# Group B's attention with the exponentials as the stationary operand and the row sums from a column of ones

### What is the reference?

```python
def attend(q, k, v):
    # q (B, Hq, Lq, dh), k/v (B, Hkv, Lk, dh), dh = 128
    ...
    s = jnp.einsum('bkgqd,bkld->bkgql', qi, k).astype(jnp.float32) * scale
    p = jax.nn.softmax(s, axis=-1).astype(v.dtype)
    return jnp.einsum('bkgql,bkld->bkgqd', p, v)
...
    qb = rope_2d(rms_norm(qb, g_qnorm[l]))
    kb = rope_2d(rms_norm(kb, g_knorm[l]))
    kb_all = jnp.concatenate([cache_b_k[:, l], kb], axis=2)
    vb_all = jnp.concatenate([cache_b_v[:, l], vb], axis=2)
    ob = attend(qb, kb_all, vb_all)
    o = jnp.concatenate([merge_heads(oa), merge_heads(ob)], axis=-1) @ w_out[l]
```

### What was edited?

The product with the values is turned over. For each 128 queries the exponentials are the stationary operand, and the moving one is the values of the block of keys with a column of ones behind them: 129 columns. The output then lies as queries x head dimension, with the row sum in column 128; two blocks of queries share a bank. VectorE takes the reciprocal of one number per query and multiplies, into a bf16 buffer, and TensorE turns the result back (`b_T`, one transpose for each 128 queries), three steps after the unit's last product in the latent part and one step after it in the context part. The turned result is copied out by ScalarE in the latent part and by VectorE in the context part. ScalarE's logarithm and exponential for the sums, in the context part, are gone. The plan's cost of a product goes from 0.44 to 0.22, a turn counts 0.22, and the totals 106 and 28 stay. The values in SBUF get rows of 130 elements per head.

```diff
@@ -495,20 +495,26 @@
         per = 10 if g else 1
         ns = len(steps)
         use = [()]
-        for i in range(ns + 2):
+        lag = 3 if g else 1
+        for i in range(ns + 2 + lag):
             if i < ns:
                 h, s, c = steps[i]
                 b = sbanks[i % len(sbanks)]
                 p.add("b_s", g, i, h, s, c, b, p.bank((b,), (("b_e", (g, i)),)))
                 yield 0.22
-            if i >= 2:
+            if 0 <= i - 2 - lag and steps[i - 2 - lag][2] == per - 1:
+                h, s, c = steps[i - 2 - lag]
+                u = (i - 2 - lag) // per
+                p.add("b_T", g, h, s, ozb[u % len(ozb)][0], u)
+                yield 0.22
+            if 0 <= i - 2 < ns:
                 h, s, c = steps[i - 2]
                 u = (i - 2) // per
                 ob, zb = ozb[u % len(ozb)]
                 if c == 0:
-                    use[0] = p.bank((ob, zb), (("ot_B", (g, u)),))
-                p.add("b_o", g, i - 2, h, s, c, ob, zb, use[0], u, c == per - 1)
-                yield 0.44
+                    use[0] = p.bank((ob, zb) if g else (ob,), (("ot_B", (g, u)),))
+                p.add("b_o", g, i - 2, h, s, c, ob, zb, use[0], u, p.newstat(4) if c == per - 1 else -1)
+                yield 0.22
 
     def final(g):
         for t in (7, 4, 5, 6, 0, 1, 2, 3):
@@ -795,6 +801,10 @@
 
         def stat(i, n=1):
             return stats[:, i:i + n]
+
+        def vB(c):
+
+            return vBs[:, c, :, :] if c < 9 else vB9[:, :, :]
 
         ropeR = mf(138, 512).rearrange("p (z t d) -> p z t d", z=2, t=8)
         hT = mb(H_AT, 16384).rearrange("p (c t) -> p c t", c=16)
@@ -1148,7 +1158,7 @@
                                  start=True, stop=True)
                 m.then_inc(*by("b_full", (g, i)))
 
-            def b_o(g, i, h, s, c, ob, zb, u, un, end):
+            def b_o(g, i, h, s, c, ob, zb, u, un, st):
                 if c == 0:
                     for o in u:
                         q.wait_ge(*to(*o))
@@ -1161,10 +1171,16 @@
                 every = (c,) if g else (0, 1)
                 last = 9 if g else 1
                 for a, cc in enumerate(every):
-                    e.matmul(out=bank(ob)[:, 0:n], lhsT=vB[:, chunk(g, s, cc)[1], h // 4, :], rhs=pt[:, a * n:(a + 1) * n], start=cc == 0, stop=cc == last)
-                for a, cc in enumerate(every):
-                    m = e.matmul(out=bank(zb)[:, 0:n], lhsT=onesb[:, :], rhs=pt[:, a * n:(a + 1) * n], start=cc == 0, stop=cc == last)
+                    for qb in range(n // 128):
+                        m = e.matmul(out=bank((ob, zb)[qb // 2])[:, (qb % 2) * 256:(qb % 2) * 256 + 129], lhsT=pt[:, a * n + qb * 128:a * n + (qb + 1) * 128],
+                                     rhs=vB(chunk(g, s, cc)[1])[:, h // 4, 0:129], start=cc == 0 and qb % 2 == 0, stop=cc == last and qb % 2 == 1)
                 m.then_inc(*by("b_pv", (g, i)))
+
+            def b_T(g, h, s, ob, un):
+                q.wait_ge(*to("b_nrm", (g, un)))
+                for k in range(4 if g else 2):
+                    m = e.transpose(out=bankb(ob)[:, k * 128:(k + 1) * 128], in_=on[un % 2][:, k * 128:(k + 1) * 128], identity=identb[:])
+                m.then_inc(*by("b_t", (g, un)))
 
             def o_mm(g, t, j, b, u, st):
                 name = "out%d_%d" % (g, j)
@@ -1403,15 +1419,11 @@
                     q.wait_ge(*to("b_pv", (g, i - 4)))
                 e.activation(out=PTB[i % 4], in_=bank(b), func=AF.Exp, bias=negB[:, g:g + 1], scale=1.0).then_inc(*by("b_e", (g, i)))
 
-            def b_o(g, i, h, s, c, ob, zb, u, un, end):
-                if g == 0 and end:
-                    q.wait_ge(*to("b_pv", (g, i)))
-                    if un > 1:
-                        q.wait_ge(*to("ot_B", (g, un - 2)))
-                    r = rz[un % 2][:, 0:256]
-                    e.activation(out=r, in_=bank(zb)[:, 0:256], func=AF.Ln).then_inc(*by("b_ln", un))
-                    q.wait_ge(*to("b_ln", un))
-                    e.activation(out=r, in_=r, func=AF.Exp, scale=-1.0).then_inc(*by("b_r", un))
+            def b_T(g, h, s, ob, un):
+                if g == 0:
+                    return
+                q.wait_ge(*to("b_t", (g, un)))
+                e.copy(out=OT[:, 8 + h, s * 512:(s + 1) * 512], in_=bankb(ob)[:, 0:512]).then_inc(*by("ot_B", (g, un)))
 
             def o_out(g, t, j, b, st):
                 q.wait_ge(*to("o_full", (g, t, j)))
@@ -1667,7 +1679,9 @@
                         q.wait_ge(*to("yo2", (1, 6, 0)))
                         q.wait_ge(*to("yo3", (1, 7, 0)))
                     q.wait_ge(*to("in_out", key))
-                    e.tensor_copy(out=vB[:, 2 + key[2], :, :], in_=mf(stg, 512)[:, 256:512].rearrange("p (h d) -> p h d", h=2)).then_inc(*by("vB_out", key))
+                    if key[2] == 0:
+                        e.memset(ap=vBs[:, :, :, 128:129], constant=1.0)
+                    e.tensor_copy(out=vB(2 + key[2])[:, :, 0:128], in_=mf(stg, 512)[:, 256:512].rearrange("p (h d) -> p h d", h=2)).then_inc(*by("vB_out", key))
 
             def norm_sum(key, sq, st, nh):
                 q.wait_ge(*to("tok_sq", key))
@@ -1748,19 +1762,28 @@
                 n = a_geom(key)[1] + 256
                 e.tensor_copy(out=PTA1[i % 2][:, 0:n], in_=bankb(4)[:, 0:n]).then_inc(*by("a_pt_d", key))
 
-            def b_o(g, i, h, s, c, ob, zb, u, un, end):
-                if not end:
+            def b_o(g, i, h, s, c, ob, zb, u, un, st):
+                if st < 0:
                     return
-                n = 512 if g else 256
-                r = rz[un % 2][:, 0:n]
+                q.wait_ge(*to("b_pv", (g, i)))
+                if un > 1:
+                    q.wait_ge(*to("b_t", (g, un - 2)))
+                two = [bank(b).rearrange("p (a k) -> p a k", a=2) for b in ((ob, zb) if g else (ob,))]
+                for k, o3 in enumerate(two):
+                    m = e.reciprocal(out=stat(st + 2 * k, 2).unsqueeze(2), in_=o3[:, :, 128:129])
+                m.then_inc(*by("b_inv", (g, un)))
+                q.wait_ge(*to("b_inv", (g, un)))
+                for k, o3 in enumerate(two):
+                    m = e.tensor_tensor(out=on[un % 2][:, k * 256:(k + 1) * 256].rearrange("p (a d) -> p a d", a=2), in0=o3[:, :, 0:128],
+                                        in1=stat(st + 2 * k, 2).unsqueeze(2).to_broadcast([128, 2, 128]), op=ALU.mult)
+                m.then_inc(*by("b_nrm", (g, un)))
+
+            def b_T(g, h, s, ob, un):
                 if g:
-                    q.wait_ge(*to("b_pv", (g, i)))
-                    e.reciprocal(out=r, in_=bank(zb)[:, 0:n]).then_inc(*by("b_inv", un))
-                    q.wait_ge(*to("b_inv", un))
-                else:
-                    q.wait_ge(*to("b_r", un))
-                    q.wait_ge(*to("yo%d" % (2 + h // 4), (1, 2 + h // 4, 0)))
-                e.tensor_tensor(out=OT[:, 8 + h, s * n:(s + 1) * n], in0=bank(ob)[:, 0:n], in1=r, op=ALU.mult).then_inc(*by("ot_B", (g, un)))
+                    return
+                q.wait_ge(*to("b_t", (g, un)))
+                q.wait_ge(*to("yo%d" % (2 + h // 4), (1, 2 + h // 4, 0)))
+                e.tensor_copy(out=OT[:, 8 + h, s * 256:(s + 1) * 256], in_=bankb(ob)[:, 0:256]).then_inc(*by("ot_B", (g, un)))
 
             def o_out(g, t, j, b, st):
                 q.wait_ge(*to("gt", (0, g)))
@@ -1894,7 +1917,7 @@
                 q.wait_ge(*to("mc_full", (0, 2)))
                 for ch in range(2):
                     rows = slice(ch * 128, (ch + 1) * 128)
-                    e.dma_start(out=vB[:, ch, :, :], in_=cbv[:, rows, :].rearrange("h s d -> s h d")).then_inc(*dma_by("bv", ch))
+                    e.dma_start(out=vB(ch)[:, :, 0:128], in_=cbv[:, rows, :].rearrange("h s d -> s h d")).then_inc(*dma_by("bv", ch))
                     e.dma_start(out=mb(a + ch * 0.5, 256).rearrange("p (h d) -> p h d", h=2),
                                 in_=cbk[:, rows, :].rearrange("h s d -> s h d")).then_inc(*dma_by("bk", ch))
 ```

More of the change, by code:

```diff
@@ L774, in build_program @@
         maskb = sb("maskb", (128, 64), BF16)
-        onesb = sb("onesb", (128, 128), BF16)
+        vB9 = sb("vB9", (128, 2, 130), BF16)
         negB = sb("negB", (128, 4), F32)
@@ L812, in build_program @@
                       mb(A_AT + 18, 5120).rearrange("p (c h d) -> p c h d", c=10, h=4))
-        qB, kB, vB = (mb(B_AT, 8192).rearrange("p (h t) -> p h t", h=8), mb(B_AT + 16, 2560).rearrange("p (h t) -> p h t", h=2),
-                      mb(B_AT + 21, 2560).rearrange("p (c h d) -> p c h d", c=10, h=2))
+        qB, kB, vBs = (mb(B_AT, 8192).rearrange("p (h t) -> p h t", h=8), mb(B_AT + 16, 2560).rearrange("p (h t) -> p h t", h=2),
+                       mb(B_AT + 21, 2340).rearrange("p (c h d) -> p c h d", c=9, h=2))
         TB = mb(S_AT, 4096).rearrange("p (h m k) -> p h m k", h=4, m=16)
@@ L822, in build_program @@
         PTB = [mb(S_AT + 13 + i, 512) for i in range(4)]
-        rz = [mf(S_AT + 17 + 2 * i, 512) for i in range(2)]
```

(9 more changed lines are left out.)

### What did one profiled run look like?

One profiled execution on the slowest core, in us unless ns is written; L12 is line 12 of the kernel. 1 busy time (PEld: TensorE's weight loads), 2 busy tenths in 40 slices (PEclk: granted clock), 3 DMA queues, 4 the chain that ended last, 5 costly groups with the idle time before them and its releaser, 6 DMA issues.

```text
span 3132.8 us, 40076 instructions; the slowest of 8 cores (3123.7 to 3132.8 us)
## 1 busy us (share of the span) xinstructions
PE 2921.3 (93%) x15020; PEld 1372.7 (44%) x15020; DVE 1307.5 (42%) x1822; ACT 1027.4 (33%) x1787; POOL 290.7 (9%) x317
## 2 busy tenths in 40 slices
PE   3768899989999999999998998989999999999997
PEld 2324533444444444444444444544444444444443
DVE  2125733555541343443344445245540343442445
ACT  3035766544322220220225246644322220220223
POOL 0012500000100000001000000000000001001001
PEclk9779999999999999999999999999999999999999
DMA  9989565595948749948937897494946737747548
GB/s 199 149 122 155 82 91 81 89 178 151 120 54 118 86 55 108 91 62 111 109 53 172 145 171 105 88 166 138 125 58 89 93 53 91 81 58 92 74 68 127
DMA packets 362707, 333.64 MB, mean 106 GB/s; under 512 B 43478, under 2 KB 343302, under 8 KB 354582
## 3 DMA queue, kind: packets, MB, share of 16 engines
q0 software_dynamic: 331536, 263.48, 64.5%
q1 hardware_dynamic: 30982, 67.60, 6.9%
HBM read 533.68 MB, written 44.07 MB: 184 GB/s over the span
## 4 chain that ended last, share of the span: by engine, by line
PE 83%; DMA 6%; ACT 3%; DVE 3%; issue 2%; POOL 1%; SPq 1%; another core or an unknown queue 1%; DVEq 0%; ACTq 0%; POOLq 0%
PE PS L1205 39%; PE PS L1219 18%; PE PS L1179 7%; PE PS L1038 7%; PE PS L1035 4%; DMA M<-w_mod 3%; PE PS L1147 1%; PE PS L947 1%; PE PS L1164 1%; PE PS L1166 1%; DMA M<-xs 1%; DMA M<-w_in 1%; DMA M<-w_up 1%; SPq L1999 1%
## 5 line engine op out<-in xcount | busy, mean ns | idle before, releaser
L1205 PE MATMUL PS<-M 128*128 128x512 bf16 x5632 | 1221.5, 380 | 13.3 <-ACT M L1435 5.6
L1205 PEld LDWEIGHTS PS<-M 128*128 128x128 bf16 x5632 | 551.6, 98 | 681.0 <-issue 20.8
L1219 PE MATMUL PS<-M 128*128 128x512 bf16 x2816 | 613.8, 380 | 0.0
L1800 DVE SCALAR_TENSOR_TENSOR M<-PS,taps,M 128x1023 f32<-128x1023 f32 (+1 forms) x176 | 225.5, 1281 | 773.6 <-ACT M L1446 773.6
L1446 ACT ACTIVATE M<-PS,taps 128x1024 f32<-128x1024 f32 x176 | 211.7, 1204 | 940.1 <-PE PS L1205 940.1
L1219 PEld LDWEIGHTS PS<-M 128*128 128x128 bf16 x2816 | 275.3, 98 | 333.4 <-issue 6.1
L1038 PE MATMUL PS<-M 128*128 128x512 bf16 x1536 | 362.5, 385 | 9.7 <-DMA M<-w_in 8.9
L1803 DVE SCALAR_TENSOR_TENSOR M<-PS,taps,M 128x1023 f32<-128x1023 f32 (+1 forms) x176 | 225.5, 1281 | 18.7 <-DVE M L1800 0.5
L1179 PE MATMUL PS<-M 128*128 128x512 bf16 x1024 | 227.0, 383 | 1.6 <-ACT M L1393 0.8
L1038 PEld LDWEIGHTS PS<-M 128*128 128x128 bf16 x1536 | 149.0, 99 | 172.8 <-issue 23.1
L1820 DVE TENSOR_TENSOR M<-PS,M 128x512 f32<-128x512 f32 x192 | 127.0, 687 | 234.0 <-PE PS L1219 234.0
(11 more groups left out here) (181 smaller groups left out, 2147.1 us busy)
## 6 DMA issues: line engine op xcount, KB each, us to landing
M<-w_up POOLq DMA_DIRECT2D x80, 1024.0 KB, 17.7
M<-w_mod POOLq DMA_DIRECT2D x24, 2048.0 KB, 30.2
M<-w_down POOLq DMA_DIRECT2D x32, 1408.0 KB, 12.8
M<-w_in POOLq DMA_DIRECT2D x18, 2048.0 KB, 22.6
M<-xs SPq DMA_DIRECT2D x16, 1024.0 KB, 13.4
M<-w_out POOLq DMA_DIRECT2D x8, 2048.0 KB, 24.7
M<-xp SPq DMA_DIRECT2D x16, 1024.0 KB, 8.2
ys<-M SPq DMA_DIRECT2D x8, 1024.0 KB, 6.0
```

The source lines that it names most:

```text
L1205: m = e.matmul(out=bank(pb + tb), lhsT=W[:, c, hf * 256 + ci * 128:hf * 256 + (ci + 1) * 128], rhs=hT[:, c, tb * 512:(tb + 1) * 512], star ...
L1219: m = e.matmul(out=bank(b), lhsT=gT[:, k, t * 128:(t + 1) * 128], rhs=W[:, k, :], start=k == 0, stop=k == 10)
L1800: e.scalar_tensor_tensor(out=a3[:, :, 1:ln], in0=p3[:, :, 0:ln - 1], scalar=taps[:, 0, ch:ch + 1], in1=a3[:, :, 1:ln], op0=ALU.mult, op1=A ...
```

### What were the times without the change?

| | before |
|---|---|
| time, median of 3 runs | 3130.84 us (3130.3 to 3139.36) |
| the profiled execution | 3134.34 us, span of its slowest core (core 2) 3132.8 us |
| TensorE matmul busy | 2921.3 us, 93% |
| TensorE weight load busy | 1372.7 us, 44% |
| VectorE, ScalarE busy | 1307.5 us (42%), 1027.4 us (33%) |
| chain that ended last | TensorE 83%, DMA 6%, ScalarE 3%, VectorE 3% |
| granted TensorE clock, all cores | 0.974 to 0.977 |
| group B of the latent part | about 402 to 580 us in the span |
| group B of the context part | about 1951 to 2014 us |

### What happened to the run time?

The kernel now needs 0.66% more time.

| | before | changed |
|---|---|---|
| time, median of 4 runs | 3130.57 us | 3153.61 us |
| ratio, 95% interval | | 1.0066 [1.0047, 1.0084] |
| span of the slowest core in the profile | 3132.8 us (core 2) | 3152.2 us (core 7) |
| the same for core 7 | 3123.7 us | 3152.2 us |
| TensorE matmul busy | 2921.3 us | 2904.6 us |

What follows compares the result with a forecast made beforehand. The prediction took TensorE to bound the kernel, with little of its saving arriving. Losses of 5 us in the latent and 10 in the context part, slightly discounted, on 3130.57 us gave 3142 us, range 3110 to 3166.

Steps and rivals of the forecast that it cites:

- The context part's term: Context part: TensorE stands some 0.8 us at about half of 32 units, 13 us, less 3 saved, a loss of 10.
- the latent part's loss: Latent part: two waits, 15 us together, turn a gain of some 10 us into a loss of about 5.
- the forecast 3: Context part: cheaper products and turns on TensorE save some 3 us.
- some 30 us: Latent part: TensorE's products save 33 us, less 3.6 for 64 turns; little of this was expected to arrive.
- The plan's shift: Latent part: about 7 steps instead of 5 per half tile, group B ending near the middle of vA1's tile 4.
- two waits for their weights: vA1's modulation blocks after tiles 6 and 8: TensorE waits for loads of 17.2 us, 15 us together.
- a gain of 10: Latent part: TensorE's cheaper products gain some 10 us before the waits for modulation weights are counted.
- The copies on ScalarE: Latent part: 16 copies of some 0.6 us join ScalarE and take most of 0.2 us gained per half tile.
- the mixed stretch: Latent part, where group B's steps run among half tiles of projection: gains some 0.2 us per half tile before copies.
- 5 + 10: Whole kernel: a loss of about 5 us in the latent part plus 10 in the context part, slightly discounted.

### Why was the prediction right, and which terms were off?

The forecast was slower, 3142 us in a range of 3110 to 3166; measured were 3153.6. The direction held, and so did the two mechanisms behind it, TensorE standing at the turns of the context part and ScalarE's pace in the latent part. The context part's term was too small, and the latent part's loss came out about right because two of its terms were wrong in opposite directions.

**The main cause: in the context part TensorE stands at each turn until VectorE has divided.** The prediction put these stands at about half of 32 units, some 0.8 us each, 13 us in all. They were 15 on every core, of 1.25 us on average and up to 1.9, 18.8 us in all, and the context part's group B stage grew from 95.0 to 113.2 us. With the turn moved one step later (and four output banks for two) the waits fell to 1.5 us, the stage to 92.7 us, and the whole kernel to the time of the kernel before, ratio 1.0001 [0.9978, 1.0024]; with the four banks alone nothing changed (113.1 us). This is the term that was mis-sized: 0.8 us counted the reciprocal, the multiplication and their hand-overs, and five stands are just that, 0.73 us. It did not count that VectorE takes its work in the plan's order. In the eight stands of 1.5 us and more it first waits for ScalarE's copy of a projection tile (0.59 us) and moves it on (0.43 us). Fifteen stands of 0.73 us would have been 11 us; the other 8 are this queue.

**The matmuls themselves are cheaper, as forecast.** Four products of 129 columns cost 0.057 us each where two of 512 cost 0.43 together. In the context part, with the stands removed, 2.3 us of the forecast 3 remain as a gain.

**In the latent part almost nothing of some 30 us arrived, as forecast.** The stage took 179.7 us in the median core against 179.1. The traces show where the saving went. Count each matmul at its duration less 0.16 us, which gives a 512-column one its 0.216 us, and call the rest of the distance between two starts standing. TensorE's own work in the stage then fell from 164.0 to 135.3 us (medians of the eight cores), close to the 29 that 33 of products less 3.6 of turns make, and its standing before the scores grew from 8.2 to 33.3 us. With the turn moved, the plan's total set from 106 to 74 and the copies given to VectorE that standing was 29.1 us and the stage 173.2; with ScalarE taking the exponentials of half the queries alone on top of that, 14.9 us and 161.3. So ScalarE's exponentials are what keeps most of the saving from arriving. The remaining stands fit the round trip through two score banks; that more banks would free them is not shown.

**The plan's shift was real, and about its loss the sum was close by luck.** The steps cost the plan less, the total stayed at 106, and group B ended in the middle of vA1's tile 4, as forecast; kA1 went from 85.4 to 107.0 us. The prediction had the modulation blocks after tiles 6 and 8, with loads of 17.2 us that start at the block before, and from that two waits for their weights, 15 us together. The blocks stand after tiles 5 and 8. The load for the first began 25.8 us ahead of its block and cost no wait; the second had three tiles of bare projection over it, 10.4 us, and cost 7.0 us on core 7, 3.9 to 7.0 over the cores, where the kernel before already waited 2.0 to 4.3 us. Against the 15 us the prediction set a gain of 10, and that was not there either: the 28.7 us of saved work met 25.1 us of new standing before the scores. The forecast loss was 5 us; the median core lost 0.6. Setting the total from 106 to 74 alone shortened the stage by 6.4 us, of which the projection behind it (qA1) took 0.9 back.

**The copies on ScalarE were priced too high.** They were to eat most of what the mixed stretch gains; given to VectorE alone they brought 1 to 3 us of their 9.4.

The forecast sum was 5 + 10, slightly discounted to 11. In the median core 18.2 us came from the context part, 0.6 from the latent part and 1.0 from qA1 behind it (25.1 to 26.1 us), 19.8 together; the span of the median core grew by 19.7 us, and the time, which is that of the slowest core, by 23.

### What carries over to other kernels?

Work that one engine hands to another and takes back belongs as many steps later in the in-order program as the round trip lasts, counted with what the other engine has queued ahead; here one more step was worth 20 us. A unit's own chain of 0.7 us was a poor guide to it: behind other work it took up to 1.9. When a step gets cheaper, set anew whatever spreads steps by their cost, or they crowd to the front and leave a bare stretch under which other loads no longer hide; here that was worth 5 to 6 us. A saving on the busiest engine is worth only what the next engine's pace leaves of it: here 28.7 us of matmul time, in a loop where exponentials already ran back to back, turned into 25.1 us of standing.

### What did the hardware show unexpectedly?

A stand of 7.0 us of TensorE cost more than its length: the modulation block behind it took 1.90 us where the one before took 1.05, and the next 9 matmuls 3.83 us, 0.43 each instead of 0.216. This is the lower of the clock's two levels, 1.2 against 2.4 GHz, and the granted clock of the stretch from 560 to 579 us was 0.81. In the context stage, with stands of up to 1.9 us one after the other, it stayed at 1.00 (1960 to 2030 us). In the first 31 us of that stage, where group A's waits of 2.7 and 4.3 us stand, it was 0.78, but that was so before the change too (0.77), so it has no part in the difference. The windows of the changed kernel's core 7 show it (start:end, length, busy us of TensorE, weight loads, VectorE, ScalarE and GpSimd with instruction counts, granted clock, DMA share, GB/s):

```profile
560.00:579.10 19.10, 12.09 (x63) 4.98 (x62) 0.42 (x2) 1.76 (x3) 0.73 (x1) 0.81 0.69 110
...
1929.20:1960.00 30.80, 18.93 (x121) 10.10 (x121) 12.82 (x37) 12.38 (x30) 2.05 (x2) 0.78 0.75 120
1960.00:1996.00 36.00, 28.78 (x221) 16.69 (x219) 14.37 (x50) 13.81 (x23) 0.00 (x0) 1.00 0.13 38
1996.00:2030.00 34.00, 24.65 (x184) 13.79 (x182) 13.14 (x46) 9.85 (x16) 1.38 (x1) 1.00 0.57 101
```
